# A decoder layer on one core: the second output gate's weights in eight pieces, their lower parts on VectorE

### Which function is being tuned?

```python
proj = jnp.dot(h, w_in)                      # w_in: 1024 x 5632
hq, hf, hi, hg, aq, ak, av, ua, ub = jnp.split(proj, splits, axis=-1)
# 8 sequences, 2048 cached positions each, 512 values a position
k_past = cache_k[l][page_table].reshape(bs, n_pages * PAGE_SIZE, AT_HEADS, AT_DH)
v_past = cache_v[l][page_table].reshape(bs, n_pages * PAGE_SIZE, AT_HEADS, AT_DH)
o_b = moba_attend(q, k_all, v_all, pos).reshape(B, T, AT_WIDTH)
merged = jax.nn.sigmoid(ua) * jnp.dot(o_a, w_proj_a) + jax.nn.sigmoid(ub) * jnp.dot(o_b, w_proj_b)
```

### What does the change do?

The gate's weights come in eight loads of 128 columns and all 1024 rows (0.5 MB) behind key units 3, 6, ..., 24, each in a ring slot of its own. Each piece is split whole, and its lower part is made by VectorE behind the transposes of key units 5, 8, ..., 26, instead of by GpSimd. TensorE multiplies one whole piece behind key units 6, 9, ..., 27, into one bank of PSUM, where it did one half of a load. ScalarE's order is changed to suit. The amount of computation is the same.

```diff
@@ buffers
-    wk_hi = sb("wk_hi", [P, 4, 256], F32R, "split_area", 24576)
-    wk_lo = sb("wk_lo", [P, 4, 256], F32R, "split_area", 28672)
+    wk_hi = sb("wk_hi", [P, DT, P], F32R, "split_area", 24576)
+    wk_lo = sb("wk_lo", [P, DT, P], F32R, "split_area", 28672)
@@ the ring
         RING.append(("key", u))
-        if u in (5, 11, 17, 23):
-            RING.append(("in", WK[u // 6]))
+        if u % 3 == 0 and 3 <= u <= 24:
+            RING.append(("piece", u // 3 - 1))
+    def piece(n):
+        return ring[:, n % NSLOT, 0:DT * P].rearrange("p (k n) -> p k n", n=P)
@@ slot_free, SyncE
+                elif kind == "piece":
+                    sp.wait_ge(sem("lo_split"), 4 * NF + i + 1)
...
+                elif kind == "piece":
+                    slot_free(n)
+                    sp.dma_start(piece(n), w_src("w_in", 0, 9 * BC + P * i, rows=D, width=P)).then_inc(sem(f"w_landed{n % NSLOT}"), 16)
@@ GpSimd
             scale_level(1)
-            lo_k(14, 0)
-            lo_k(14, 1)
+            for b in range(4, NSEQ):
+                queries(b)
             diff(2)
-            queries(4)
-            queries(5)
-            queries(6)
-            queries(7)
...
             scale_level(3)
-            lo_k(15, 0)
-            lo_k(15, 1)
             diff(4)
...
-            for w in (16, 17):
-                lo_k(w, 0)
-                lo_k(w, 1)
@@ ScalarE
+            def hi_k(i):
+
+                n = N_OF["piece", i]
+                act.wait_ge(sem(f"w_landed{n % NSLOT}"), 16 * in_slot(n))
+                act.wait_ge(sem("w_used"), 4 * NF + i)
+                act.activation(wk_hi[:, :, :], piece(n), ACT.Copy).then_inc(sem("hi_split"), 1)
...
             scores(0)
-            hi_k(14, 0)
-            hi_k(14, 1)
+            hi_k(0)
+            hi_k(1)
+            evac_k(0)
             raw_scores(1)
             scores(1)
             level_exp(2)
-            evac_k(14)
+            hi_k(2)
+            evac_k(1)
...
@@ VectorE
+            def lo_k(i):
+
+                dve.wait_ge(sem("hi_split"), 4 * NF + i + 1)
+                dve.tensor_tensor(wk_lo[:, :, :], piece(N_OF["piece", i]), wk_hi[:, :, :].bitcast(F32), ALU.subtract).then_inc(sem("lo_split"), 1)
...
                 if u % 2 == 0 and 6 <= u < 22:
                     keep((u - 6) // 2)
+                if u % 3 == 2 and 5 <= u < 29:
+                    lo_k((u - 5) // 3)
@@ TensorE
+            def dense_k(i):
+
+                pe.wait_ge(sem("lo_split"), 4 * NF + i + 1)
+                if i >= 2:
+                    pe.wait_ge(sem("tile_out"), 4 * NF + i - 1)
+                for kt in range(DT):
+                    ins = three(ps[:, 4 + i % 2, 0:T], (wk_hi[:, kt, :], wk_lo[:, kt, :]), h_hi[:, kt, :], h_lo[:, kt, :], kt == 0, kt == DT - 1)
+                ins.then_inc(sem("w_used"), 1)
...
             for i in range(8):
-                between.setdefault(6 + 3 * i, []).append(lambda i=i: dense_k(14 + i // 2, i % 2))
+                between.setdefault(6 + 3 * i, []).append(lambda i=i: dense_k(i))
```

More of the change, by code:

```diff
@@ L257, in build @@
     NF = 7
-    WK, WL = range(14, 18), range(18, 22)
+    NPC, WL = 8, range(18, 22)
     NKU = NVU = 4 * NSEQ
@@ L276, in build @@
         RING.append(("key", u))
-        if u in (5, 11, 17, 23):
-            RING.append(("in", WK[u // 6]))
-    NB_ = len(RING)
+        if u % 3 == 0 and 3 <= u <= 24:
+            RING.append(("piece", u // 3 - 1))
     RING += [("in", w) for w in WL[:3]] + [("value", 0), ("value", 1), ("in", WL[3])]
@@ L283, in build @@
     N_OF = {r: n for n, r in enumerate(RING)}
-    assert B0 == 110 and NA == 38
+    BW = B0 - 22
+    assert BW % NSLOT == 0
     def in_slot(n):
-        pages = RING[n][0] in ("key", "value")
-        return sum((RING[m][0] in ("key", "value")) == pages for m in range(n % NSLOT, n + 1, NSLOT))
+        pages = ("key", "value")
+        kinds = pages if RING[n][0] in pages else ("ada", "in", "piece")
+        return sum(RING[m][0] in kinds for m in range(n % NSLOT, n + 1, NSLOT))
     def w_src(name, row, col, rows=BK * P, width=BC):
         return inp[name][0, bass.ds(row, rows), bass.ds(col, width)].rearrange("(k p) n -> p k n", p=P)
-    def slot8(s):
-        return ring[:, s, :].rearrange("p (k n) -> p k n", n=256)
+    def piece(n):
+        return ring[:, n % NSLOT, 0:DT * P].rearrange("p (k n) -> p k n", n=P)
     def slot4(s):
@@ L341, in load_in @@
                 slot_free(n)
[L342 to L347, removed]
+                g = GROUPS[w // 2] if w < 2 * NF else 7 + (w - WL[0]) // 2
+                sp.dma_start(slot4(n % NSLOT), w_src("w_in", w % 2 * BK * P, g * BC)).then_inc(sem(f"w_landed{n % NSLOT}"), 16)
             for n in range(NA):
@@ L393, in _ @@
                 for k in range(2):
-                    sp.wait_ge(sem("lo_split"), 2 * (n - NSLOT - 88 + 1))
+                    sp.wait_ge(sem("lo_split"), 2 * (n - NSLOT - BW + 1))
                     sp.dma_start(slot4(n % NSLOT), w_src("w_out", k * BK * P, cg * BC)).then_inc(sem(f"w_landed{n % NSLOT}"), 16)
@@ L405, in _ @@
             for k in range(2):
-                load_gu(n - NSLOT - 88 + 1, n % NSLOT, 0, k)
+                load_gu(n - NSLOT - BW + 1, n % NSLOT, 0, k)
                 n += 1
@@ L409, in _ @@
                 for j in range(4):
-                    load_gu(i * 4 + (n + j - NSLOT - 88 + 1), (n + j) % NSLOT, i * 2 + (1 + j // 2), j % 2)
+                    load_gu(i * 4 + (n + j - NSLOT - BW + 1), (n + j) % NSLOT, i * 2 + (1 + j // 2), j % 2)
             n += 20
@@ L491, in _ @@
             pool.wait_ge(sem("q_spread"), 1)
[L492 to L496, removed]
             queries(0)
@@ L582, in hi_late, with evac_k @@
                 act.activation(wl_hi[:, k, :], slot4(n % NSLOT)[:, k, :], ACT.Copy).then_inc(sem("hi_split"), 1)
[L584 to L600, removed]
+            def hi_k(i):
[3 more added lines that the diff above has]
+                act.activation(wk_hi[:, :, :], piece(n), ACT.Copy).then_inc(sem("hi_split"), 1)
+            def evac_k(i):
+                act.wait_ge(sem("w_used"), 4 * NF + i + 1)
+                act.activation(proj[:, UB + i, :], ps[:, 4 + i % 2, 0:T], ACT.Copy).then_inc(sem("tile_out"), 1)
             def evac_ada(g):
@@ L614, in evac_tile @@
                 if j < 3:
-                    act.wait_ge(sem("tile_done"), g * 3 + (j + 1) + (len(WK) if late else 0))
+                    act.wait_ge(sem("tile_done"), g * 3 + (j + 1))
                 else:
-                    act.wait_ge(sem("w_used"), 4 * g + 4 + (2 * len(WK) if late else 0))
+                    act.wait_ge(sem("w_used"), 4 * g + 4 + (NPC if late else 0))
                 b, to = (3 + j, UA + 4 * (g - NF) + j) if late else (j, GROUPS[g] * 4 + j)
@@ L710, in _ @@
             level_exp(2)
-            evac_k(14)
+            hi_k(2)
+            evac_k(1)
             level_exp(3)
             raw_scores(2)
-            hi_k(15, 0)
             scores(2)
-            hi_k(15, 1)
             level_exp(4)
+            hi_k(3)
+            evac_k(2)
             level_exp(5)
             raw_scores(3)
-            evac_k(15)
             scores(3)
+            hi_k(4)
+            evac_k(3)
             level_exp(6)
-            hi_k(16, 0)
-            hi_k(16, 1)
+            hi_k(5)
+            evac_k(4)
             raw_scores(4)
             scores(4)
-            evac_k(16)
+            hi_k(6)
+            evac_k(5)
             raw_scores(5)
-            hi_k(17, 0)
             scores(5)
+            hi_k(7)
+            evac_k(6)
             act.wait_ge(sem("d_done"), 1)
             act.activation(D0[:, :, :], ps[:, 2, :].rearrange("p (h d) -> p h d", h=HH), ACT.Copy).then_inc(sem("d0_ready"), 1)
-            hi_k(17, 1)
             raw_scores(6)
-            evac_k(17)
+            evac_k(7)
             scores(6)
@@ L811, in hi_b @@
             def hi_b(w, rows=BK):
-                n = w + 88
+                n = w + BW
                 s = n % NSLOT
-                before = sum(kind in ("ada", "in") for kind, _ in RING[s::NSLOT]) + (2 if w >= 52 else 0)
-                hi(w, "w_landed", s, 16 * (before + (n - (B0 if w < 52 else 52 + 88)) // NSLOT + 1), w % 2, rows)
+                before = sum(kind in ("ada", "in", "piece") for kind, _ in RING[s::NSLOT]) + (2 if w >= 52 else 0)
+                hi(w, "w_landed", s, 16 * (before + (n - (B0 if w < 52 else 52 + BW)) // NSLOT + 1), w % 2, rows)
             act.wait_ge(sem("oa_ready"), HH)
@@ L1302, in lo_b @@
             def lo_b(w, rows=BK):
-                lo(w, (w + 88) % NSLOT, w % 2, rows)
+                lo(w, (w + BW) % NSLOT, w % 2, rows)
             def gated(cg, j):
```

### Where does the old version spend its time?

One profiled execution on the slowest core, in us unless ns is written; L12 is line 12 of the kernel. 1 busy time (PEld: TensorE's weight loads), 2 busy tenths in 40 slices (PEclk: granted clock), 3 DMA queues, 4 the chain that ended last, 5 costly groups with the idle time before them and its releaser, 6 DMA issues.

```text
span 756.7 us, 13015 instructions
## 1 busy us (share of the span) xinstructions
PE 650.0 (86%) x5219; PEld 545.0 (72%) x5219; DVE 396.1 (52%) x490; ACT 274.3 (36%) x391; POOL 88.1 (12%) x86
## 2 busy tenths in 40 slices
PE   4759999997696864789998759996999999999996
PEld 1238898875585753587333329985999999999996
DVE  0551475456684555676586325758635453543522
ACT  1232526355122211246312122344645454532421
POOL 2040001203647402000000000001100000000001
PEclk9859999998987989799978969998999999999988
DMA  9895947779577385987999999450465546445201
GB/s 339 318 347 194 352 170 240 244 276 360 163 285 261 129 294 197 385 238 253 332 337 324 317 342 278 154 180 1 137 197 155 173 133 191 145 152 181 91 1 63
DMA packets 98355, 168.94 MB, mean 223 GB/s; under 512 B 6449, under 2 KB 41961, under 8 KB 95106
## 3 DMA queue, kind: packets, MB, share of 16 engines
q1 hardware_dynamic: 92434, 162.85, 63.1%
q10 hardware_dynamic: 5152, 3.08, 1.4%
q0 software_dynamic: 720, 2.32, 0.8%
HBM read 163.51 MB, written 4.72 MB: 222 GB/s over the span
## 4 chain that ended last, share of the span: by engine, by line
PE 63%; DMA 11%; SPq 8%; DVE 8%; issue 3%; POOL 3%; ACT 3%; POOLq 0%; DVEq 0%; ACTq 0%
PE ps L1456 17%; PE ps L1457 16%; PE ps L1458 16%; SPq L313 6%; DMA ring<-cache_k 4%; DMA ring<-w_in 4%; DVE KT L1116 2%; SPq L307 2%; DMA ring<-w_ada 2%; PE ps L1623 2%; POOL wk_lo L495 2%; PE ps L1467 2%; DMA ring<-cache_v 1%; PE ps L1847 1%; PE ps L1676 1%
## 5 line engine op out<-in xcount | busy, mean ns | idle before, releaser
L949 DVE TENSOR_TENSOR w_lo<-ring,w_hi 128x1024 fp32r<-128x1024 f32 (+1 forms) x112 | 134.4, 1226 | 123.2 <-ACT w_hi L567 123.1
L1456 PE MATMUL ps<-h_hi,w_hi 128*128 128x288 f32 x576 | 173.9, 302 | 11.4 <-POOL h_lo L448 6.4
L1457 PE MATMUL ps<-h_lo,w_hi 128*128 128x288 f32 x576 | 172.0, 299 | 0.0
L1458 PE MATMUL ps<-h_hi,w_lo 128*128 128x288 f32 x576 | 171.4, 298 | 0.0
L567 ACT ACTIVATE w_hi<-ring 128x1024 fp32r<-128x1024 f32 (+1 forms) x112 | 113.7, 1039 | 146.6 <-PE ps L1458 90.1
L1456 PEld LDWEIGHTS ps<-h_hi,w_hi 128*128 128x128 f32 x576 | 109.9, 191 | 18.7 <-issue 15.2
L1458 PEld LDWEIGHTS ps<-h_hi,w_lo 128*128 128x128 f32 x576 | 110.4, 192 | 0.0
L1457 PEld LDWEIGHTS ps<-h_lo,w_hi 128*128 128x128 f32 x576 | 110.1, 191 | 0.1
L1116 DVE STREAM_TRANSPOSE KT<-ring 128x2048 f32<-128x2048 f32 x32 | 73.5, 2302 | 44.9 <-DMA ring<-cache_k 38.5
L1623 PE MATMUL ps<-KT,Wk 128*32 128x128 f32 x1024 | 39.3, 302 | 41.4 <-DVE KT L1116 41.4
L1623 PEld LDWEIGHTS ps<-KT,Wk 128*32 128x32 f32 x1024 | 29.7, 120 | 51.0 <-DVE KT L1116 38.6
(11 more groups left out here) (322 smaller groups left out, 1075.1 us busy)
## 6 DMA issues: line engine op xcount, KB each, us to landing
ring<-cache_k SPq DMA_DIRECT2D x128, 256.0 KB, 4.5
ring<-cache_v SPq DMA_DIRECT2D x128, 256.0 KB, 3.9
ring<-w_ada SPq DMA_DIRECT2D x24, 1024.0 KB, 7.7
ring<-w_in SPq DMA_DIRECT2D x22, 1024.0 KB, 7.6
ring<-w_gu SPq DMA_DIRECT2D x44, 512.0 KB, 4.6
ring<-w_down SPq DMA_DIRECT2D x10, 1024.0 KB, 5.0
ring<-w_out SPq DMA_DIRECT2D x4, 1024.0 KB, 7.1
S<-state_hgrn SPq DMA_DIRECT2D x4, 512.0 KB, 7.7
```

The lines of the kernel that those rows point to most:

```text
L949: dve.tensor_tensor(w_lo[:, par, k, :], slot4(s)[:, k, :], w_hi[:, par, k, :].bitcast(F32), ALU.subtract).then_inc(sem("lo_split"), 1)
L1456: pe.matmul(dst, h, x_hi, start=first, stop=False)
L1457: pe.matmul(dst, h, x_lo, start=False, stop=False)
L1458: return pe.matmul(dst, l, x_hi, start=False, stop=last)
```

### How long did it take before?

| what | before |
|---|---|
| time, median of 3 runs | 754.27 us (753.85 to 757.11) |
| profiled execution, its own time | 758.49 us |
| span of the profile | 756.7 us |
| TensorE matmul busy | 650.0 us (86%) |
| VectorE busy | 396.1 us (52%) |
| ScalarE busy | 274.3 us (36%) |
| GpSimd busy | 88.1 us (12%) |
| TensorE busy from 165 to 320 us (the stage of the cached keys) | 109.25 of 155 us |
| VectorE busy in the same stretch | 93.07 us |
| GpSimd busy in the same stretch | 55.79 us |
| one lower part of 128x1024 on VectorE elsewhere in the kernel (mean) | 1226 ns |
| one transpose of a key unit on VectorE (median) | 2311 ns |

### Did it help?

New time over old: 1.0098, so slower.

The changed kernel takes 765.38 us (median of 4 runs, 761.31 to 771.48) against 755.69 us for the kernel before on the same chip (753.85 to 757.34): ratio 1.0098, 95% interval 1.0049 to 1.0146. It is slower by about 1%, just above the range of the prediction.

What follows compares the result with a forecast made beforehand. It took the in-order ring's late slot release, not TensorE or VectorE, to bound the key stage. Seven steps lose 2 us, the start slips 0.5 us, the end returns 3.5 us: -1 us, so 753 us, between 741 and 764 us.

Steps and rivals of the forecast that it cites:

- Its mechanism: Key stage: loads go in order through a ring of four slots; a slot released late holds back every key behind it.
- the step from one piece to the next: Key stage, one lower part to the next: 15.2 us against 14.9 us before, so seven steps lose 2 us.
- 1.3 us on top: Added to each 13.9 us step: VectorE's masked copies and block sums, and the piece's short-line transfer ahead of the keys.
- the 5.2 us forecast: Within each step: four page loads until the key behind the piece is turned, 5.2 us.
- the forecast of -1 us: Sum for the key stage: seven steps lose 2 us, the end gives back 3.5 us, the start slips 0.5 us.
- Start and end of the stage: Key stage: start slips about 0.5 us; four keys instead of five behind the last lower part give back 3.5 us.
- What the stage gains reaches the end: Key stage to kernel end: the stage's gain carries through, as TensorE waits on it; sum -1 us.
- The way to slower: Key stage: short-line transfers and TensorE's clock stretch steps to 17 us, seven lose 14 us, kernel 764 us; slower 0.30.

### Why was the prediction wrong?

The prediction took the change as neither gain nor loss (753 us, 741 to 764 us); it measured 765.38 us against 755.69 us, ratio 1.0098. Its mechanism, an in-order ring in which a slot that is released late holds back the keys behind it, was right; one term of its sum, the step from one piece to the next, was too small.

**The main cause.** The eight pieces of the gate's weights share one slot of the ring, loads go out in order, and a slot comes free only with its lower part. On VectorE that was made 5.9 us after the upper part was ready (4.4 us of waiting for its turn behind transposes and copies, 1.5 us of work), but 2.4 us after it when the changed kernel's lower parts were put back on GpSimd. As one key unit only was in hand at that moment, VectorE then idled for the next key (4.91 us in a step of just the mean length), and the step from piece to piece was 16.6 us; before the change the step from one half of a load to the next was 14.9 us. With nothing changed but the pieces' place in the ring, one key unit later, the step was 13.3 us and the kernel took 740.19 us against 758.81 us (ratio 0.977); one unit earlier, 21.7 us and 802.85 us (1.058). With the lower parts back on GpSimd and the ring as changed, the step was 13.8 us and the ratio 0.989. With VectorE still making them, but each one transpose earlier, the step was 15.2 us and the ratio 0.999. So the split itself costs nothing, and with VectorE's work unchanged the loss goes when the slot is released sooner or when one more key is in hand: the loss is a slot released late, in a ring that keeps too little in hand. Whether VectorE's added work costs something smaller besides is open (below).

**The step, 15.2 us predicted, 16.6 us measured.** This is the term that failed. The prediction added up 13.9 us from rows of the trace before the change and put 1.3 us on top, an estimate for VectorE's copies and sums and for the piece's transfer ahead of the key; what the rows left out came to 2.7 us. From the issue of a piece to the transpose of the first key behind it the rows gave 6.9 us (1.7 us to issue the piece, 5.2 us for the key); measured were 7.7 us on the mean of seven, though the issue took 0.9 us and not 1.7 us. So the key itself took 6.8 us, 1.6 us more than the 5.2 us forecast; that it lands behind the 0.5 MB of the piece is the likely reason, but no run takes those bytes away. The way to the next key was 3.4 us (3.5 us predicted). From there to the lower part it was 4.0 us, of which the rows gave 2.3 us for a transpose. The lower part with the release took 1.6 us (1.23 us predicted), as three of eight ran beside GpSimd and took 2.0 to 2.1 us. The parts add up to 16.6 us. Over seven steps the surplus of 1.4 us makes 9.8 us, which turns the forecast of -1 us into a loss of nearly 9 us. The measured slowdown is 9.7 us, with an interval of about 4 to 11 us, so that it comes so near is in part chance.

**Start and end of the stage, right.** A slip of 0.5 us at the start was forecast, 0.6 us measured; 3.5 us back from four keys behind the last lower part instead of five, 4.0 us measured (19.3 us from the lower part's end to the last transpose before, 15.3 us after). Seven steps' loss (11.8 us) with the slip (0.6 us), less those 4.0 us and the 1.1 us by which the lower part itself is shorter on VectorE, is 7.3 us, and the last transpose starts 7.3 us later. That 1.1 us was missing from the prediction's sum.

**What the stage gains reaches the end, right.** With the pieces one unit later the last transpose started 28.6 us earlier than as changed, and the kernel was faster than before by 2.3%, where the change was slower by 1%: about 25 us between them.

**The way to slower, half right.** It named short lines and TensorE's clock as what could stretch the step to 17 us. The step came near that (16.6 us), but not by the lines: with lines of 1024 bytes the kernel took 765.77 us, ratio 1.0108. Nor was it TensorE: its granted clock in the stage was 0.86 before and 0.84 after, and VectorE waited 43.8 us for keys, 2.8 us with transposes and 4.7 us with copies for TensorE. By the prediction's own terms a step of 17 us makes 765 to 766 us and not 764 us, so the upper end of the range stood 1 to 2 us below what its own way to slower gives.

**What stays open.** With pieces one unit later and the lower parts on GpSimd the ratio was 0.964, against 0.977 with VectorE; had the engine counted through the release alone, 0.968 or more was expected. The earlier release (0.7 us a step) and the work taken from VectorE (1.5 us a step) come together there, and no run parts them. With the ring as changed, VectorE making each lower part one transpose earlier gave 0.999: VectorE's waits for keys fell from 43.8 to 14.7 us, but those for the upper part rose from 3.9 to 20.9 us.

### What carries over to other kernels?

When weights and pages share an in-order ring, count the loads already in hand at the moment a slot comes free: one key unit more or less here moved the kernel by 25 us or more, far beyond the 1.2 us of the operation that was moved. A faster engine that makes its part in a later turn releases the slot later: compare the time from "input ready" to "output done" (2.4 us on the slow engine, 5.9 us on the fast one), not the durations alone (2.36 and 1.22 us). And an operation that frees a buffer goes neither behind other work of its engine nor so early that the engine waits for its input: made one transpose earlier, the lower parts took away 29.1 us of waits for keys and brought 17.0 us of waits for the upper part.

### What did the runs show of the hardware?

Three of the eight lower parts on VectorE took 2.0 to 2.1 us instead of 1.2 us; each began while GpSimd was at a subtraction or product of its own. For the one that began at 240.63 us and took 2.13 us, GpSimd's timeline:

```profile
240.53 1.15 POOL L479 TENSOR_TENSOR hx<-hb 128x576 f32<-128x576 f32 x1
```

GpSimd's operation ends at 241.68 us and VectorE's at 242.76 us, 1.08 us later; in the other two cases VectorE's ends 1.08 and 1.09 us after GpSimd's as well. So VectorE did next to nothing until GpSimd was done. The Trainium skill, page "SBUF — State Buffer", section "SBUF: two separate sides", says that a VectorE operation with two SBUF inputs and a GpSimd operation that reads SBUF take a shared port pair as an exclusive lock, and that whichever starts first holds it for the whole instruction. These three rows agree, at a price of 0.8 to 0.9 us each. With the piece in lines of 1024 bytes one lower part began first, at 236.45 us, and took 1.22 us; there GpSimd paid, with 2.48 us for a product that took 1.66 us as changed:

```profile
236.71 2.48 POOL L489 TENSOR_TENSOR hx<-hx,proj 128x576 f32<-128x576 f32 x1 [1.27 <-ACT hx L675]
```

Doubling the lines of a 0.5 MB load from 512 to 1024 bytes brought the key behind it to VectorE only 0.2 us sooner (7.5 against 7.7 us); the prediction had named these lines as part of what could stretch a step to 17 us.
